# An eighth ring place up to slot 224, in the memory of the second half's normalized rows, with places handed out by longest unused

## What was changed

`places_of_slots` gives every slot the open place that was taken longest ago. Places 0 to 6 are always open, place 7 (the two tiles of `h2` of half 1) up to slot 224, and 8 to 11 (the former 7 to 10) from slot 256 on. The step `ffn` of half 1 waits until the last slot in place 7 has been used.

```diff
-WIDER = 11
+PLACES = 12
+TILE_HELD = 7
+HELD_UNTIL = 224
 WIDE_FROM = 256
-SECOND = (7, 8, 9, 10, 4, 5, 6, 0, 1, 2, 3)
+def places_of_slots():
+    taken, spots = {}, []
+    for g in range(NT * SLOTS):
+        open_now = list(range(RING)) + ([TILE_HELD] if g < HELD_UNTIL else [])
+        open_now += list(range(TILE_HELD + 1, PLACES)) if g >= WIDE_FROM else []
+        place = min(open_now, key=lambda p: (taken[p] if p in taken else -1, p))
+        taken[place] = g
+        spots.append(place)
+    return spots
...
-        acts = sb("acts", [P, 3, WIDER])
-        diag = sb("diag", [P, WIDER, P])
+        acts = sb("acts", [P, 3, PLACES])
+        diag = sb("diag", [P, PLACES, P])
...
         rows_at = [ring[:, i, :] for i in range(RING)]
+        rows_at += [h2[:, TPH:NT, :].rearrange("p t n -> p (t n)")]
         rows_at += [hT[:, 4 * i:4 * i + 4, :].rearrange("p k t -> p (k t)") for i in range(2)]
         rows_at += [oT[:, :, :].rearrange("p h t -> p (h t)"), mem_kv[:, :]]
+        spots = places_of_slots()
         def spot(g):
-            return g % RING if g < WIDE_FROM else SECOND[(g - WIDE_FROM) % WIDER]
+            return spots[g]
...
-            elif g < RING:
+            elif spot(g) <= TILE_HELD:
                 engine.wait_ge(used, 1)
...
                     for t in range(TPH):
+                        if f == 1:
+                            held = [g for g in range(NT * SLOTS) if spot(g) == TILE_HELD]
+                            assert not ON_DVE.intersection(held)
+                            dve.wait_ge(used, 1 + n_pe(held[-1] + 1))
                         dve.wait_ge(ssq_done, TPH * f + t + 1)
```

More of the change, by code:

```diff
@@ L418, in build @@
         gd_done, ge_done, idx_done, gate_done = sem("gd_done"), sem("ge_done"), sem("idx_done"), sem("gate_done")
-        landed = [sem(f"landed{i}") for i in range(WIDER)]
+        landed = [sem(f"landed{i}") for i in range(PLACES)]
         dot, gel, wgt, dia, used = sem("dot"), sem("gel"), sem("wgt"), sem("dia"), sem("used")
```

## The computation

```python
def peer(h, w_q, sub_keys, u, v):
    q = (hf @ w_q).reshape(T, PEER_HEADS, 2, PEER_DQ // 2)
    s = jnp.einsum('thpd,hpkd->thpk', q, sub_keys)
    top_s, top_i = lax.top_k(s, PEER_TOPK)
    ...
    best_s, best_pos = lax.top_k(cand_s, PEER_TOPK)
    expert_idx = jnp.take_along_axis(cand_i, best_pos, axis=-1)
    gate = jax.nn.softmax(best_s, axis=-1)
    def block(args):
        xb, idxb, gb = args
        ub = jnp.take(u, idxb, axis=0)
        act = jax.nn.gelu(jnp.einsum('td,thkd->thk', xb, ub), approximate=False)
        vb = jnp.take(v, idxb, axis=0)
        return jnp.einsum('thk,thkd->td', gb * act, vb)
```

## Where the time went without the edit

| | before |
|---|---|
| measured, median of 3 | 1961.67 us |
| profiled execution | 1956.79 us, span 1955.0 us |
| mean granted TensorE clock | 0.953 |
| PE busy | 1680.3 us (86%) |
| DVE busy | 1176.1 us (60%) |
| ACT busy | 786.5 us (40%) |
| POOL busy | 572.2 us (29%) |
| gathers (q0) | 536.90 MB, 67.0% of the 16 DMA engines' span |
| HBM read | 641.26 MB |

### Profiler output for the unedited kernel

One profiled execution on the slowest core, in us unless ns is written; L12 is line 12 of the kernel. 1 busy time (PEld: TensorE's weight loads), 2 busy tenths in 40 slices (PEclk: granted clock), 3 DMA queues, 4 the chain that ended last, 5 costly groups with the idle time before them and its releaser, 6 DMA issues. The chain is left out here.

```text
span 1955.0 us, 18454 instructions
## 1 busy us (share of the span) xinstructions
PE 1680.3 (86%) x5504; PEld 1020.3 (52%) x5504; DVE 1176.1 (60%) x3005; ACT 786.5 (40%) x2015; POOL 572.2 (29%) x516
## 2 busy tenths in 40 slices
PE   7999989898899798887689998769998787978776
PEld 5558878787555354534367775535553332322222
DVE  2003543211678888886766665677878998545444
ACT  2113233301344444445555553434444455333333
POOL 0000000000244443432434332334444453533331
PEclk9999999999999999988889998889999888999999
DMA  5322212235799999998999999999999999999997
GB/s 209 126 86 73 89 68 105 90 139 191 292 404 421 418 396 421 420 379 304 413 371 418 419 421 421 416 385 414 421 420 408 403 421 404 417 422 422 421 421 298
DMA packets 92948, 644.57 MB, mean 330 GB/s; under 512 B 10288, under 2 KB 11440, under 8 KB 16944
## 3 DMA queue, kind: packets, MB, share of 16 engines
q0 software_dynamic: 73728, 536.90, 67.0%
q1 hardware_dynamic: 18544, 104.39, 13.9%
q10 hardware_dynamic: 576, 2.10, 0.3%
HBM read 641.26 MB, written 2.10 MB: 329 GB/s over the span
## 5 line engine op out<-in xcount | busy, mean ns | idle before, releaser
L569 PE MATMUL wide<-arena,diag 128*128 128x512 f32 x1412 | 700.2, 638 | 186.0 <-ACT diag L795 184.3
L534 POOL DMA_INDIRECT arena<-in_uv,arena x417 | 474.8, 1139 | 1210.4 <-DVE arena L1274 521.0
L1025 DVE CUSTOM_DVE_ANT_0 arena<-arena 128x1024 f32<-128x1024 f32 x417 | 498.2, 1221 | 175.5 <-DMA arena<-in_uv,arena 174.1
L569 PEld LDWEIGHTS wide<-arena,diag 128*128 128x128 f32 x1412 | 271.8, 201 | 549.4 <-ACT diag L795 294.2
L557 PE MATMUL bank<-hT,W 128*128 128x256 f32 (+2 forms) x1600 | 407.1, 410 | 6.9 <-ACT ys L899 4.5
L557 PEld LDWEIGHTS bank<-hT,W 128*128 128x128 f32 x1600 | 309.0, 194 | 112.1 <-issue 75.9
L792 ACT ACTIVATE acts<-acts 128x1 f32<-128x1 f32 x448 | 89.4, 199 | 462.2 <-DVE acts L1025 461.9
L795 ACT ACTIVATE diag<-diag,acts 128x128 f32<-128x128 f32 x448 | 179.9, 402 | 42.0 <-ACT acts L792 0.7
L786 ACT ACTIVATE diag<-cst,arena 128x128 f32<-128x128 f32 x448 | 173.3, 387 | 0.1
L557 PE MATMUL bank<-mx,W 128*128 128x256 f32 x512 | 115.2, 379 | 0.7 <-ACT mx L958 0.7
L557 PEld LDWEIGHTS bank<-mx,W 128*128 128x128 f32 x512 | 97.0, 190 | 25.0 <-issue 13.2
(11 more groups left out here) (171 smaller groups left out, 1545.9 us busy)
## 6 DMA issues: line engine op xcount, KB each, us to landing
W<-in_w_in SPq DMA_DIRECT2D x52, 1024.0 KB, 5.1
W<-in_w_pq SPq DMA_DIRECT2D x16, 1024.0 KB, 8.7
W<-in_w_br SPq DMA_DIRECT2D x24, 512.0 KB, 6.0
W<-in_w_out SPq DMA_DIRECT2D x8, 1024.0 KB, 8.8
arena<-in_uv,arena POOLq DMA_INDIRECT x417, 12.5
W<-in_w_kv SPq DMA_DIRECT2D x4, 1024.0 KB, 13.1
hT<-in_xT SPq DMA_DIRECT2D x4, 512.0 KB, 9.1
arena<-in_x SPq DMA_DIRECT2D x4, 512.0 KB, 9.4
```

The source lines that it names most:

```text
L534: pool.indirect_dma_start(rows_at[spot(g)], None, a["uv"], bass.IndirectOffsetOnAxis(ap=idx[:, t, k:k + 1], axis=0))\
L569: last = mm(wide[:, 512 * c:512 * c + 512], diag[:, s, :], rows_at[s][:, D + 512 * c:D + 512 * c + 512], start=first, stop=False, skip_gro ...
L1025: ve.tensor_tensor_reduce(rows_at[s][:, 0:D], rows_at[s][:, 0:D], h2[:, t, :], 1.0, 0.0, ALU.mult, ALU.add, acts[:, 0, s:s + 1]).then_inc( ...
```

## On the chip

The kernel needs nearly the same time, 0.21% less.

The changed kernel takes 1955.38 us (median of 20 runs, 1952.96 to 1957.84); the kernel before takes 1959.75 us (20 runs, 1957.30 to 1965.59). The ratio is 0.9979 with a 95% interval of [0.9973, 0.9985]. That is 4.4 us less, and the times also lie closer together. The profiled execution of before took 1956.79 us, 3.0 us less than the median, so the two profiles, with spans of 1955.0 and 1953.6 us, differ by less than the medians do.

What follows compares the result with a forecast made beforehand. The prediction took the DMA engines to bound the kernel from the first gather on; two pauses giving back 2.5 us each, 5 us together, took 1961.67 us to 1956.7 us, taken as 1956.5 us, between 1946 and 1965 us.

Steps and rivals of the forecast that it cites:

- two pauses: DMA idle just after the gathers start (50 us at share 0.77) and after 890 us; each gives back at most 2.5 us.
- Only DMA idle time that is filled moves the end: Whole kernel: bytes stay the same, so the end moves only by DMA idle time the new place fills.
- the idle time: DMA idle of 11.5 us at the gathers' start, 9.5 us from 890 to 940 us, 2 us before that; 23 us in all.
- From 540 us on the DMA engines are full, and an eighth place brings nothing sooner: 540 to 590 us at share 1.00, 1040 to 1200 us at 1.01: an extra request only stands in the queue.
- From the first gather on the DMA engines bound the kernel: From the first gather to the end, the DMA engines were taken as the kernel's limit.
- The start and the stretch after 890 us give one slot of 2.5 us each: One pause at the gathers' start, one after 890 us, each one slot of 1.05 MB; 5 us together.
- The consumers set the pace from 840 to 1000 us: In the second idle stretch gathers wait for TensorE, TensorE for ScalarE's diagonal (46.9 us); the place doesn't make them faster.
- Closing the place at 224 and the new wait cost nothing: Normalization waits for slot 223, some 15 slots behind; seven places from 224 to 256 are DMA-bound, so the gain stays.
- Weights would be late with one more gather in flight, 1969 us: Strongest way to slower: weight blocks sharing the DMA engines delayed, some 8 us of waits; slower had chance 0.13.

## Review

### Why the time fell by 4.4 us, and where the forecast was right and wrong

The forecast was 1956.5 us, 5 us less, from one more slot of 2.5 us fetched in each of two pauses. Measured were 1955.4 us, 4.4 us less than 1959.75 us.

The main cause is that the DMA engines have moved one more slot by 1100 us: 237.1 MB from 506 us on, against 236.1 MB before. One slot of 1.05 MB is 2.5 us at 420 GB/s. The lead reaches the end by way of slot 256. The DMA engines are full up to 1240 us (420 GB/s in both kernels), so the data come that much sooner up to slot 239, whose dot product begins at 1233.98 instead of 1236.41 us. From there VectorE takes another 45 us for the normalized rows and the first expert indices of the second half of the tokens, with dot products among them, and GpSimd waits for these indices: it issues the gather of slot 256 at 1279.30 instead of 1282.02 us. From slot 256 on both kernels take places in the same order. Over the eleven kernels that were profiled (the eighth place open in eight choices of slots, no eighth place, and six places instead of seven in two choices of slots) the profiled time is the time of slot 256's gather plus 674.5 to 676.1 us. The three with 237.1 MB or more took 1955.4 to 1955.8 us; the eight with 236.6 MB or less took 1956.8 to 1977.5 us.

The DMA engines aren't the limit all the way from 1100 us to the end. They run dry once more while the indices are worked out (412 GB/s from 1240 to 1280 us and 336 from there to 1300 us before, 392 and 387 after), and how long the engines take from slot 239 to slot 256 is as much a part of the end as the bytes.

The pair of profiles is 1.4 us apart, the medians are 4.4 us apart. What the medians have beyond the one slot is not shown. The slow end of the times is gone (20 runs of before lie between 1957.3 and 1965.6 us, of after between 1953.0 and 1957.8 us), but which wait makes an execution of before a late one was not profiled.

Point by point:

- *Only DMA idle time that is filled moves the end.* Right in the main. The times follow the megabytes moved by 1100 us, though not finely: three profiles with 236.1 MB took 1956.8, 1959.9 and 1960.1 us. The count begins at 506 us, and in the two later ones the first gather was issued 1.0 and 1.8 us later than in the first. With the place open for slots 177 to 223 alone, behind the idle time, the kernel took 1959.97 us against 1959.13 us. The Trainium skill, on its page "DMA: Bandwidth & Descriptors", section "Where 436 GB/s comes from", gives 435.2 GB/s as the ceiling of the 16 ports into SBUF. The rows agree in that no stretch passes it: 420 to 421 GB/s is the most that the windows shown here reach, at a DMA share of 1.01.
- *From 540 us on the DMA engines are full, and an eighth place brings nothing sooner.* Wrong, the step that failed. Share 1.00 at 410 GB/s wasn't full: four profiles with eight places there moved 416 to 417 GB/s from 506 to 840 us, the five with seven through this stretch 410 to 415. At 840 us the changed kernel is 2.0 MB ahead, most of it won behind 540 us. On the other side the stretch is the dearest of all: six places instead of seven in the first 128 slots cost 17.7 us.
- *From the first gather on the DMA engines bound the kernel.* Right only in part. The forecast left out the wait for the indices before slot 256 (11.3 us of GpSimd before, 11.2 after), during which the DMA engines run dry in both kernels.
- *The start and the stretch after 890 us give one slot of 2.5 us each.* The sum of 5 us came close, but by luck as far as its terms go. From 490 to 540 us the rate rose from 300 to 307 GB/s, which is 0.35 MB, a third of a slot; from 840 to 1000 us it stayed at 356 GB/s. Nor is one slot the most that a place can bring in such a stretch: six places instead of seven moved 7.7 MB less from 506 to 840 us, some seven slots. The terms don't stand alone either. With the place open for slots 0 to 127 alone the ratio was 0.9997, for 129 to 175 alone 1.0005, for 0 to 175 it was 0.9982 [0.9973, 0.9991]. The lead won ahead of 840 us stays only if the place stays open through the stretch from 840 to 1000 us; closed at slot 128, that stretch moved 348 GB/s instead of 356. And the slot that an opening at 129 wins there (364 to 365 GB/s) can be lost again: in the profile of 129 to 175 alone VectorE came to slot 128 at 877.85 us instead of 874.32 us, and the kernel took 1961.52 us.
- *The consumers set the pace from 840 to 1000 us.* Right. TensorE's waits for ScalarE's diagonal there are 44.6 us after and 46.9 us before.
- *Closing the place at 224 and the new wait cost nothing.* Right as far as it can be measured: closed at 176 instead the ratio was 0.9982, closed at 224 it is 0.9979. Where the new wait stands VectorE idles 2.92 us, as before (2.89), and both times for ScalarE. From 1100 to 1240 us, with seven places again from slot 224 on, the rate is 420 GB/s in both.
- *Weights would be late with one more gather in flight, 1969 us.* It didn't come: the weight blocks of the input projection land after 5.2 us in the median (5.1 before), those of the query after 8.9 us (8.7).

My first account after the result fell as well. It took the return of the dot products to their old times near 1007 us for the loss of all that had been won, and put the gain into slots 177 to 223. The dot products do return there, where TensorE is busy 100 of 100 us, but 1.0 MB of lead stays, and by slot 239 the dot products are 2.4 us ahead again.

Open is why the times of the changed kernel lie closer together, and whether the place in the first 128 slots does it. Alone it gains nothing in the median (0.9997 and, with 177 to 223 added, 0.9998); its 11 runs lie between 1957.6 and 1961.7 us, 33 runs of before on the same chip between 1956.3 and 1964.6 us, too few to tell. Two limits in a row, the engines' lateness and the missing slot, of which the larger one sets the end, would explain it; it wasn't isolated. In the four profiles with eight places from the start the first gather was also issued 0.3 to 1.8 us later than before, for a reason that no run shows; this may take from the gain. The kernel with 129 to 223 alone is undecided as well: its profiled execution took 1955.59 us, as short as with the whole change, its median was 1958.15 us against 1959.13 us (ratio 0.9993 [0.9984, 1.0002]).

### What to carry to other kernels

Find the wait that all the rest hangs on, here the gather that needs new indices, and count the megabytes moved and the slots used up to there. In this kernel an eighth place brought about one transfer of lead, and only when it stayed open through the stretch with the idle time; closed ahead of that stretch the transfer was given back. Don't take one transfer for the most that a place can bring: the seventh place in the first 128 slots brought some seven (7.7 MB). Dot products or matmuls that come sooner, or no longer come sooner, in the middle of the trace don't decide it: the lead of 2.8 us at slot 72 was gone at slot 168 and 2.4 us again at slot 239. A delay of 20 us from the first 128 slots reached the end whole.

### What the runs showed that was not expected

- The worth of a place is very uneven: in the first 128 slots the seventh is worth 17.7 us, the eighth alone nothing measurable (0.9997 [0.9988, 1.0006]), and in slots 129 to 175 the seventh is worth 1.4 us or nothing (1.0004 [0.9994, 1.0014]).
- The end hangs on one gather. Over eleven kernels whose profiled times range over 22 us, the time from slot 256's gather to the end differs by 1.6 us.
- A DMA share of 1.00 can hide some idle time: 410 GB/s at 1.00 became 421 GB/s at 1.01 between 540 and 590 us. The eighth place isn't needed for it in every execution: with the place open only from slot 97 on, or only from 177 on, this stretch had 421 and 417 GB/s.
- The profiled execution of before took 1956.79 us against a median of 1959.75 us. For changes of 0.2% one pair of profiles understates or invents the difference: these spans differ by 1.4 us, the medians by 4.4 us.
